# Decay added on TensorE instead of subtracted on VectorE, and the V copy moved to the start of a unit, in a three-layer mixer kernel

## The chip, the cores and the metric

One core of one Trainium2 chip. The time is device microseconds from the first to the last instruction of one launch; lower is better.

## The reference

Three residual layers over a sequence of 512 tokens with 2048 features (batch 1), all in float32. The first mixes an RWKV-7 recurrence, pooling and stick-breaking attention. The second ("even") mixes attention over chunks of 64 tokens with a learned relative bias, and an S5 state-space model with a gated linear unit. The third ("odd") is forgetting attention. What the change touches is the attention of the second and the third layer.

```
# second layer, per head (64 wide): each token sees its chunk and the 8 before it
s = q k^T / sqrt(dh) + bias[rel]        # masked
o = softmax(s) v;   out = o * silu(gate)

# third layer, 16 heads of 128, causal
log_f = log_sigmoid(f_logit + b_forget)       # (tokens, heads)
c     = cumsum(log_f, over tokens)
s     = q k^T / sqrt(dh) + c[query] - c[key]  # keys after the query are masked
o     = softmax(s) v;   out = x + (o * silu(z)) @ w_out
```

The term c[query] is the same for a whole row of scores and drops out of the softmax, so the kernel only subtracts c[key].

## The kernel before

Features lie on partitions, tokens on the free axis: a tile is 128 x 512. Weights come as a stream of tiles of 128 output features, in two halves of 512 KB each. For each half SyncE loads `raw` (L249), ScalarE rounds it to `w_hi` in fp32r (`cast`, L486), GpSimd makes the rest `w_lo` (L2360), and TensorE runs 24 matmuls for it, eight times three products: w_hi x act_hi, w_lo x act_hi, w_hi x act_lo (`gemm`, L288 to L290). The casts stand two tiles ahead of their use, ScalarE does them by hand-written places in its list: `taken(n)` is cast, wait for the gemm of tile n, take it out of PSUM, cast. Engines meet only through semaphores. `Steps` is a semaphore whose increments have names: `V.wait(pe, "kc", u)` makes TensorE wait for VectorE's step kc of unit u.

**Even stage.** Eight units (EV_PAIRS) of two heads. In a unit TensorE runs: scores of both heads (L1638, f32), the two halves of the gemm of the next unit's V tile, transposes of the probabilities (L1650), first half of the next unit's gate tile, probabilities times values (L1659, step "pv"), transposes of the next unit's V (`turn`, L1671), second half of the gate tile. q and k were projected earlier and are loaded from memory (`load_qk`). VectorE adds the bias to the scores in PSUM, takes maxima, scales; ScalarE makes exponentials (L1705) and copies. The copy of the turned V into `ev_v` (L1724, `values`) stands at the end of ScalarE's unit, ahead of `take(u + 1, 1)`, which takes the gate tile out with Silu:

```
if more:
    S.wait(act, "pv", u)
    values(u + 1)
    V.wait(act, "mix", u)
    take(u + 1, 1)
```

The scores of unit u + 1 wait on TensorE for that copy (`ev_copied`).

**Odd stage.** Sixteen units of one head. TensorE: transposes of V (L1436), scores (L1444, f32, four blocks of 128, 256, 384 and 512 keys), gemm of the next unit's q tile, transposes of the probabilities (L1452), gemm of k, probabilities times values (L1462), gemms of v and gate. VectorE in a unit: copies of q and k (L1561 "qc", L1563 "kc"), then, when the scores are there, four subtractions of `at_decay` from them in PSUM (L1569), the causal mask on the diagonal blocks (L1573), maxima (L1576), and after ScalarE's exponentials (L1516) the scaling (L1581). `at_decay` is one head's cumulative sum in all 128 partitions, loaded for each unit by ScalarE's DMA queue (L1537). In the last unit the gemms are those of the output projection, two tiles side by side (`early`, L305 to L307), on tiles that ScalarE copies (`mix_round`, L414) and GpSimd splits (`mix_rest`, L420).

**Between them.** `forget_tensor`, `forget_scalar` and `forget_vector` make the cumulative sum: gemm of the gate tile, log-sigmoid on ScalarE and VectorE, scan on VectorE (L1852). ScalarE then waits for "cum", stores it to memory (`decays`, L1837), waits for the store, and loads the first head's row, before its next cast (L486).

Of the kernel before, what the change touches and what calls it, by code (L numbers as in the profile page):

```python
# [15 lines left out]
F32 = mybir.dt.float32  # L16
# [6 lines left out]
P = 128  # L23
T = 512
# [85 lines left out]
def slots(arena, first, count=1):  # L110

    return arena[:, first * T:(first + count) * T]
# [55 lines left out]
def build_program(nc, stream, x, params, consts, rel_bias, lora, pool_w, s5_b, s5_c, out):  # L168
    with ExitStack() as ctx:
        def sb(name, shape, dt=F32):  # L170
            return ctx.enter_context(nc.sbuf_tensor(name, shape, dt))

        def sem(name):
            return ctx.enter_context(nc.semaphore(name))
# [1204 lines left out]
        at_pt = slots(arena, 11, 3)[:, 0:ZW]  # L1379
        at_bias = slots(arena, 18, 8).rearrange("p (h k) -> p h k", k=256)  # L1380
        at_cmask = slots(arena, 15)[:, 0:P]
        FR = ODD_HEADS
        at_cum = slots(arena, 16)
        at_st = sb("at_st", [P, 3, TB])
        at_decay = slots(arena, 17)
        decays = nc.dram_tensor("decays", (ODD_HEADS, T), F32, kind="Internal").ap()
        decay_stored = sem("decay_stored")
        decay_loaded = sem("decay_loaded")
        at_const = sem("at_const")
        bias_rows = nc.dram_tensor("bias_rows", (16, 384), F32, kind="Internal").ap()  # L1390
        bias_ready = sem("bias_ready")
# [7 lines left out]
        class Attention:  # L1399


            def __init__(self, name, layer, n0, units, heads, shift, tile0, scale):
                self.layer, self.n0, self.units, self.heads, self.shift = layer, n0, units, heads, shift
                self.tile0, self.scale = tile0, scale
                hs = range(heads)
                self.pe = Steps(sem(name + "_pe"), "vt " + " ".join(f"s{h} tp{h} pv{h}" for h in hs))
                self.act = Steps(sem(name + "_act"), "vn " + " ".join(
                    " ".join(f"e{h}_{b}" for b in range(TB)) + f" pt{h}" for h in hs))
                self.dve = Steps(sem(name + "_dve"), "qc kc " + " ".join(
                    " ".join(f"dc{h}_{b}" for b in range(TB)) + f" diag{h} " + " ".join(f"mx{h}_{b}" for b in range(TB)) + f" rec{h} "  # L1410
                    + " ".join(f"sc{h}_{b}" for b in range(TB)) for h in hs) + " mix")

        odd = Attention("od", 2, N_ODD, ODD_HEADS, 1, 28, 0, float(P) ** -0.5)
# [1 line left out]
        def attention_tensor(pe, at):  # L1415
            A, V, S = at.act, at.dve, at.pe
            width = P // at.heads

            def unit(u, more):
                n = u * 4 + at.n0  # L1420
                S.start(u)

                def fill(j):
                    if more:
                        gemm(pe, n + (4 + j), (at.n0 + j) % 2, free=(evac_act, n + (3 + j - at.shift)))

                def early(k0, k1):
                    if not more:
                        if k0 == 0:
                            pe.wait_ge(evac_act, N_OUT3 - at.shift)  # L1430
                        gemm_two(pe, N_OUT3, mix_lo, KT * at.layer, k0=k0, k1=k1)

                A.wait_before(pe, u)
                pe.wait_ge(evac_act, n + (3 - at.shift))
                for b in range(TB):
                    mm = pe.transpose(ps[:, 7, b * P:(b + 1) * P], at_v_in[:, b * P:(b + 1) * P], ident[:])  # L1436
                S.mark(mm, "vt")
                for h in range(at.heads):
                    rows = slice(width * h, width * h + width)
                    V.wait(pe, "kc", u)  # L1440
                    if h:
                        A.wait(pe, "pt0", u)
                    for b in range(TB):
                        mm = pe.matmul(ps[:, 2 + b, 0:(b + 1) * P], at_q[rows, b * P:(b + 1) * P],  # L1444
                                       at_k[rows, 0:(b + 1) * P], start=True, stop=True)
                    S.mark(mm, f"s{h}")
                    fill(2 * h)
                    early(0, 5)
                    V.wait(pe, f"sc{h}_3", u)
                    for kb in range(TB):  # L1450
                        for qb in range(kb, TB):
                            mm = pe.transpose(  # L1452
                                zb[:, ZOFF[kb] + (qb - kb) * P:ZOFF[kb] + (qb - kb + 1) * P],
                                at_p[:, qb, kb * P:(kb + 1) * P], ident[:])
                    S.mark(mm, f"tp{h}")
                    fill(2 * h + 1)
                    early(5, 8)
                    A.wait(pe, f"pt{h}", u)
                    if h == 0:
                        V.wait_before(pe, u)  # L1460
                    for kb in range(TB):
                        mm = pe.matmul(ps[rows, 6, kb * P:T],  # L1462
                                       at_v[:, kb * P + width * h:kb * P + width * h + width],
                                       at_pt[:, ZOFF[kb]:ZOFF[kb] + (TB - kb) * P],
                                       start=kb == 0, stop=kb == TB - 1, skip_group_check=True)
                    S.mark(mm, f"pv{h}")
                fill(2)
                fill(3)
                early(8, KT - 1)
                S.finish()  # L1470

            for j in range(at.heads, 4):
                gemm(pe, at.n0 + j, (at.n0 + j) % 2, free=(evac_act, at.n0 + j - 1 - at.shift))
            unit(0, True)
            with pe.Fori(1, at.units - 1) as u:
                unit(u, True)
            unit(at.units - 1, False)

        def attention_scalar(act, at):
# [14 lines left out]
            def unit(u, more):  # L1494
# [16 lines left out]
                for h in range(at.heads):  # L1511
                    if h:
                        S.wait(act, f"tp{h - 1}", u)
                    for b in range(TB):
# [1 line left out]
                        A.mark(nc.scalar.activation(  # L1516
                            at_p[:, b, 0:(b + 1) * P], ps[:, 2 + b, 0:(b + 1) * P], ACT.Exp,
                            bias=at_st[:, 0, b:b + 1], accum_out=at_st[:, 1, b:b + 1]), f"e{h}_{b}")
                    if more:
                        load_decay(u + 1)  # L1520
                    fill(2 * h)
                    if not more:
                        mix_round(act, range(5, 9))
# [8 lines left out]
                    mix_round(act, range(9, KT - 1))  # L1532
                A.finish()

            def load_decay(u):

                act.dma_start(at_decay, decays[bass.ds(u, 1), :].broadcast_to([P, T])).then_inc(decay_loaded, 16)  # L1537

            act.wait_ge(decay_stored, 16)
            load_decay(0)  # L1540
            for j in range(4):
                take(0, j)
            unit(0, True)
# [4 lines left out]
        def attention_vector(dve, at):  # L1548
# [3 lines left out]
            def unit(u):  # L1552
# [8 lines left out]
                V.mark(nc.vector.tensor_copy(at_q, at_q_in), "qc")  # L1561
                dve.wait_ge(evac_act, u * 4 + (at.n0 + 2 - at.shift))
                V.mark(nc.vector.tensor_copy(at_k, at_k_in), "kc")  # L1563
                for h in range(at.heads):
                    S.wait(dve, f"s{h}", u)
                    dve.wait_ge(decay_loaded, u * 16 + 16)
                    for b in range(TB):
                        rows = ps[:, 2 + b, 0:(b + 1) * P]
                        V.mark(tt(rows, rows, at_decay[:, 0:(b + 1) * P], ALU.subtract), f"dc{h}_{b}")  # L1569
                    V.wait(dve, f"dc{h}_{TB - 1}", u)  # L1570
                    d = psf[:, 2 * T:2 * T + 3 * 640 + P + 512][:, 0:4 * 640].rearrange(
                        "p (b k) -> p b k", b=4)[:, :, 0:P]
                    then(tt(d, d, at_cmask.rearrange("p (a k) -> p a k", a=1).broadcast_to([P, TB, P]),  # L1573
# [11 lines left out]
                V.mark(tt(mix_tile(u + at.tile0), ps[:, 6, :], at_gate, ALU.mult), "mix")  # L1585
                V.finish()

            unit(0)
            with dve.Fori(1, at.units - 1) as u:
                unit(u)  # L1590
# [10 lines left out]
        qk_loaded = [sem("qk_loaded0"), sem("qk_loaded1")]  # L1601
        ev_turned = sem("ev_turned")
        ev_pe = Steps(sem("ev_pe"), "s0 s1 tp0 tp1 pv")
        ev_act = Steps(sem("ev_act"), " ".join(f"e{h}_{b}" for h in range(2) for b in EV_ORDER)
                       + " pt0 pt1")
        ev_copied = sem("ev_copied")
        ev_dve = Steps(sem("ev_dve"), " ".join(
            f"near{h} diag{h} " + " ".join(f"mx{h}_{b}" for b in EV_ORDER) for h in range(2)) + " "
            + " ".join(f"rec{h} " + " ".join(f"sc{h}_{b}" for b in range(TB)) for h in range(2)) + " mix")
# [9 lines left out]
        def even_tensor(pe):  # L1619
            A, V, S = ev_act, ev_dve, ev_pe  # L1620

            def unit(u, j, more):
# [6 lines left out]
                             halves=(h,))  # L1629

                pe.wait_ge(qk_loaded[j], (u - j) * 16 + 32)
                pe.wait_ge(ev_copied, u + 1)
                V.wait_before(pe, u)
                for b in (2, 0, 1, 3):
                    for h in range(2):
# [48 lines left out]
        def even_scalar(act):  # L1684
# [11 lines left out]

            def unit(u, j, more):
                A.start(u)
                if more:
                    load_qk(u + 1, 1 - j)  # L1700
                for h in range(2):
# [10 lines left out]
                    A.mark(nc.scalar.activation(ev_pt[:, h * ZW:(h + 1) * ZW],  # L1712
                                                psf[:, (2 + 3 * h) * T:(2 + 3 * h) * T + ZW], ACT.Copy), f"pt{h}")
                if more:
                    S.wait(act, "pv", u)
                    values(u + 1)
                    V.wait(act, "mix", u)
                    take(u + 1, 1)
                A.finish()

            def values(u):

                act.wait_ge(ev_turned, u + 1)
                nc.scalar.activation(ev_v, ps[:, 7, :], ACT.Copy).then_inc(ev_copied, 1)  # L1724

            for par in range(2):
                act.wait_ge(spilled[par], 16 * 12)
            load_qk(0, 0)
            take(0, 0)
            values(0)  # L1730
            take(0, 1)
            unit(0, 0, True)
            unit(1, 1, True)
# [80 lines left out]
            dve.wait_ge(bias_masked, 1)  # L1814


        fg = Steps(sem("fg"), "y mn n e l ls cum")
        fg_t = [slots(arena, 18 + j)[0:FR, :] for j in range(4)]

        def forget_tensor(pe):  # L1820
            pe.wait_ge(evac_dve, 2 * KT)
# [2 lines left out]
        def forget_scalar(act):  # L1824
# [8 lines left out]
            nc.scalar.activation(fg_t[2], fg_t[2], ACT.Exp).then_inc(fg.sem, 1)  # L1833
            fg.wait(act, "e", 0)
            nc.scalar.activation(fg_t[2], fg_t[2], ACT.Ln, bias=eps[0:FR, 3:4]).then_inc(fg.sem, 1)
            fg.wait(act, "cum", 0)
            act.dma_start(decays, at_cum[0:ODD_HEADS, :]).then_inc(decay_stored, 16)  # L1837

        def forget_vector(dve):

# [11 lines left out]
            nc.vector.tensor_tensor_scan(at_cum[0:FR, :], fg_t[3], fg_t[1], 0.0, ALU.mult,  # L1852
                                         ALU.add).then_inc(fg.sem, 1)
            fg.wait(dve, "cum", 0)

# [694 lines left out]
```

## Time and profile before

| what | value |
|---|---|
| median of 3 runs | 3388.64 us (3387.22 to 3389.13) |
| the profiled execution | 3389.13 us |
| its span, first to last instruction | 3387.1 us |
| granted TensorE clock, mean | 0.972 |
| busy: TensorE, VectorE, ScalarE, GpSimd | 3169.4, 1319.4, 1237.8, 1404.7 us |
| even stage, units 0 to 7 | about 1882 to 2109 us |
| forgetting gate | about 2391 to 2405 us |
| odd stage, units 0 to 15 | about 2431 to 3193 us |

Busy time of TensorE counts matmuls; weight loads ("PEld") overlap them. Matmuls are pipelined: a projection matmul is listed with 0.39 us, but the next one starts 0.23 later. An f32 matmul is two instructions in the trace.

### The profile page before, as it was taken

Reading aid. Unit: us, or ns where it says so; the run is one execution under the profiler, and the core shown is the slowest. Engines: PE = TensorE matmul, PEld = TensorE weight load, DVE = VectorE, ACT = ScalarE, POOL = GpSimd, SP = SyncE. Lnnn points to the kernel's source line nnn. Section 1 sums busy time; section 2 is a strip of 40 time slices with the busy share of each in tenths; the row PEclk is TensorE's granted clock in tenths of the full one; section 3 lists DMA queues with packets and bytes.
Section 4 is the critical chain, followed back from the end, with each engine's and each line's share of the span. In section 5 each row is a group of like instructions: output and inputs, shape, how many; then the busy total and the mean of one; then the engine's idle time right before and its main releaser. Section 6 shows DMA issues by size and latency. Waiting matters only on the chain.

```text
span 3387.1 us, 47071 instructions
## 1 busy us (share of the span) xinstructions
PE 3169.4 (94%) x17966; PEld 2423.5 (72%) x17966; DVE 1319.4 (39%) x1709; ACT 1237.8 (37%) x1675; POOL 1404.7 (41%) x677
## 2 busy tenths in 40 slices
PE   6999999889999988799999898898999999999998
PEld 5777777767777866455555676787788888888786
DVE  4555555333323142898885333412311111111112
ACT  4333333234544222343442444322333333333322
POOL 2222221423335454777783332254533333333542
PEclk9999999999999999899999998899999999999999
DMA  4211110222212423112221322243222222222242
GB/s 166 71 52 52 52 52 26 91 66 81 68 63 84 155 95 111 51 63 72 67 72 54 120 86 92 67 158 124 83 93 90 89 90 90 88 92 93 78 131 102
DMA packets 95331, 290.25 MB, mean 86 GB/s; under 512 B 10048, under 2 KB 14432, under 8 KB 94704
## 3 DMA queue, kind: packets, MB, share of 16 engines
q1 hardware_dynamic: 64512, 233.14, 21.7%
q10 hardware_dynamic: 30704, 55.43, 4.8%
q8 instruction: 90, 1.47, 0.2%
q14 instruction: 25, 0.20, 0.0%
HBM read 265.40 MB, written 23.13 MB: 85 GB/s over the span
## 4 chain that ended last, share of the span: by engine, by line
PE 65%; issue 19%; POOL 6%; DVE 4%; ACT 3%; PEld 1%; DMA 1%; PEldq 0%; ACTq 0%; POOLq 0%; DVEq 0%; SPq 0%
PE ps L288 16%; PE ps L290 16%; PE ps L289 16%; POOL w_lo L2360 5%; PE ps L1933 2%; PE ps L675 2%; PE ps L677 2%; PE ps L676 2%; POOL act_lo L474 1%; PE ps L1925 1%; PE ps L1444 1%; PE ps L1462 1%; PE ps L724 1%; PE ps L1659 1%; PE ps L1650 1%
## 5 line engine op out<-in xcount | busy, mean ns | idle before, releaser
L2360 POOL TENSOR_TENSOR w_lo<-raw,w_hi 128x1024 fp32r<-128x1024 f32 x442 | 1077.7, 2440 | 1867.5 <-ACT w_hi L486 1866.0
L288 PE MATMUL ps<-act_hi,w_hi 128*128 128x512 f32 x2624 | 1043.6, 398 | 37.5 <-POOL w_lo L2360 23.8
L290 PE MATMUL ps<-act_lo,w_hi 128*128 128x512 f32 x2624 | 1026.5, 391 | 0.0
L289 PE MATMUL ps<-act_hi,w_lo 128*128 128x512 f32 x2624 | 1025.9, 391 | 0.0
L486 ACT ACTIVATE w_hi<-raw 128x1024 fp32r<-128x1024 f32 x442 | 466.2, 1055 | 707.0 <-PE ps L290 354.0
L288 PEld LDWEIGHTS ps<-act_hi,w_hi 128*128 128x128 f32 x2624 | 495.8, 189 | 178.2 <-issue 71.4
L289 PEld LDWEIGHTS ps<-act_hi,w_lo 128*128 128x128 f32 x2624 | 496.1, 189 | 104.5 <-issue 4.3
L290 PEld LDWEIGHTS ps<-act_lo,w_hi 128*128 128x128 f32 x2624 | 495.2, 189 | 105.0
L360 DVE TENSOR_TENSOR mix<-ps,arena 128x512 f32 (+1 forms) x48 | 33.1, 692 | 439.5 <-PE ps L290 403.3
L675 PE MATMUL ps<-act_hi,w_hi 128*128 128x512 f32 x384 | 156.6, 408 | 13.9 <-ACT arena L764 13.9
L1569 DVE TENSOR_TENSOR ps<-ps,arena 128x128 f32<-128x128 f32 (+1 forms) x64 | 27.1, 492 | 347.4 <-PE ps L1444 347.4
L960 PE MATMUL ps<-act_hi,w_hi 128*128 128x512 f32 x352 | 156.0, 443 | 0.0
L677 PE MATMUL ps<-act_lo,w_hi 128*128 128x512 f32 x384 | 150.3, 391 | 0.0
L676 PE MATMUL ps<-act_hi,w_lo 128*128 128x512 f32 x384 | 150.2, 391 | 0.0
L962 PE MATMUL ps<-act_lo,w_hi 128*128 128x512 f32 x352 | 138.2, 393 | 0.0
L961 PE MATMUL ps<-act_hi,w_lo 128*128 128x512 f32 x352 | 137.9, 392 | 0.0
L1933 PE MATMUL ps<-arena 128*32 128x512 f32 x256 | 117.2, 601 | 16.0 <-ACT arena L2024 11.5
L1585 DVE TENSOR_TENSOR mix<-ps,arena 128x512 f32 (+1 forms) x16 | 11.1, 692 | 287.9 <-PE ps L1462 287.9
L305 PE MATMUL ps<-act_hi,w_hi 128*128 128x512 f32 x192 | 81.8, 426 | 33.7 <-POOL act_lo L474 17.7
L380 ACT ACTIVATE arena<-mix 128x512 f32 (+1 forms) x48 | 30.3, 631 | 224.4 <-DVE mix L360 224.3
L971 PEld LDWEIGHTS ps<-arena 64*64 64x64 f32 x2688 | 83.0, 135 | 16.7 <-ACT arena L1189 11.3
L675 PEld LDWEIGHTS ps<-act_hi,w_hi 128*128 128x128 f32 x384 | 72.5, 189 | 31.3 <-issue 17.0
(352 smaller groups left out, 4043.2 us busy)
## 6 DMA issues: line engine op xcount, KB each, us to landing
raw<-stream SPq DMA_DIRECT2D x442, 512.0 KB, 3.5
arena<-residual ACTq DMA_DIRECT2D x48, 256.0 KB, 2.7
residual<-mix ACTq DMA_DIRECT2D x32, 256.0 KB, 2.1
mix<-x ACTq DMA_DIRECT2D x4, 1024.0 KB, 9.7
residual<-arena ACTq DMA_DIRECT2D x4, 1024.0 KB, 6.3
kept_qk<-mix ACTq DMA_DIRECT2D x16, 256.0 KB, 2.0
arena<-kept_qk ACTq DMA_DIRECT2D x16, 256.0 KB, 3.6
arena<-decays ACTq DMA_DIRECT2D x16, 256.0 KB, 3.2
```

The source lines that it names most:

```text
L288: pe.matmul(dst, w_hi[:, slot, j, :], act_hi[:, kt, :], start=first, stop=False)
L289: pe.matmul(dst, w_lo[:, slot, j, :], act_hi[:, kt, :], start=False, stop=False)
L290: mm = pe.matmul(dst, w_hi[:, slot, j, :], act_lo[:, kt, :], start=False, stop=last)
L486: nc.scalar.activation(w_hi[:, s, :, :], src[:, s % 2, :, :], ACT.Copy).then_inc(cast_done, 1)
L675: self.pe.matmul(dst, w_hi[:, slot, j, :], act_hi[:, kt, :], start=kt == 0, stop=False)
L676: self.pe.matmul(dst, w_lo[:, slot, j, :], act_hi[:, kt, :], start=False, stop=False)
L677: mm = self.pe.matmul(dst, w_hi[:, slot, j, :], act_lo[:, kt, :], start=False, stop=kt == KT - 1)
L960: pe.matmul(dst, w_hi[:, slot, kt % HK, :], act_hi[:, kt, :], start=kt == 0, stop=False)
L961: pe.matmul(dst, w_lo[:, slot, kt % HK, :], act_hi[:, kt, :], start=False, stop=False)
L962: mm = pe.matmul(dst, w_hi[:, slot, kt % HK, :], act_lo[:, kt, :], start=False, stop=kt == KT - 1)
L1933: mm = pe.matmul(ps[32 * k:32 * k + 32, 6, :], s5_cs[:, e * P + 32 * k:e * P + 32 * k + 32], s5_x[j], start=j == 0, stop=j == 3, skip_grou ...
L2360: nc.gpsimd.tensor_tensor(w_lo[:, s, :, :], src[:, s % 2, :, :], w_hi[:, s, :, :].bitcast(F32), ALU.subtract).then_inc(split_done, 1)
```

## The change

Four parts.

1. The decay of the odd stage goes from VectorE to TensorE. The cumulative sum is kept as a rounded part (`hi`, partitions 0 to 31 of `at_cum`) and the rest (partitions 32 to 63). For each unit VectorE makes `at_ncum`: `at_cum` times minus one, with all partitions but the two of this head zeroed by a column of the identity (`pick`). Behind each of the four score matmuls a second one, `ones_r` (64 x 128 ones) times `at_ncum`, fp32r, 64 rows deep, adds minus the decay of the keys to every row of the scores in PSUM. TensorE waits for step "nc" in place of "kc". The four subtractions of a unit, their wait, the store of `decays` and the sixteen broadcast loads go.
2. The gate's operations run on 64 partitions (FR) where they ran on 16; VectorE gets six small operations more at the end of `forget_vector`.
3. ScalarE no longer waits for "cum", the store and its landing before its next cast.
4. In the even stage the copy of V goes from the end of a ScalarE unit to the start of the next one, behind `take(u + 1, 1)` and ahead of `load_qk`. It is a step of `ev_act` now ("vn"), and the scores wait for that.

```diff
@@ odd stage
-        FR = ODD_HEADS
+        FR = 64
-        at_decay = slots(arena, 17)
-        decays = nc.dram_tensor("decays", (ODD_HEADS, T), F32, kind="Internal").ap()
+        at_pick = sb("at_pick", [FR, 16])
+        ones_r = sb("ones_r", [FR, P], F32R)
+        at_ncum = sb("at_ncum", [FR, T], F32R)
...
-                    V.wait(pe, "kc", u)
+                    V.wait(pe, "nc", u)
...
-                        mm = pe.matmul(ps[:, 2 + b, 0:(b + 1) * P], at_q[rows, b * P:(b + 1) * P],
-                                       at_k[rows, 0:(b + 1) * P], start=True, stop=True)
+                        dst = ps[:, 2 + b, 0:(b + 1) * P]
+                        pe.matmul(dst, at_q[rows, b * P:(b + 1) * P], at_k[rows, 0:(b + 1) * P],
+                                  start=True, stop=False)
+                        mm = pe.matmul(dst, ones_r[:], at_ncum[0:FR, 0:(b + 1) * P], start=False, stop=True)
...
-                    if more:
-                        load_decay(u + 1)
...
-            act.wait_ge(decay_stored, 16)
-            load_decay(0)
...
+                then(ts(at_ncum[0:FR, :], at_cum[0:FR, :], pick(u), -1.0, ALU.mult, ALU.mult), "nc")
...
-                    dve.wait_ge(decay_loaded, u * 16 + 16)
-                    for b in range(TB):
-                        rows = ps[:, 2 + b, 0:(b + 1) * P]
-                        V.mark(tt(rows, rows, at_decay[:, 0:(b + 1) * P], ALU.subtract), f"dc{h}_{b}")
-                    V.wait(dve, f"dc{h}_{TB - 1}", u)
@@ even stage
-                pe.wait_ge(ev_copied, u + 1)
+                A.wait(pe, "vn", u)
...
                 A.start(u)
+                act.wait_ge(ev_turned, u + 1)
+                if not (isinstance(u, int) and u == 0):
+                    S.wait(act, "pv", u - 1)
+                A.mark(nc.scalar.activation(ev_v, ps[:, 7, :], ACT.Copy), "vn")
                 if more:
                     load_qk(u + 1, 1 - j)
...
                 if more:
-                    S.wait(act, "pv", u)
-                    values(u + 1)
                     V.wait(act, "mix", u)
                     take(u + 1, 1)
...
-            values(0)
@@ forgetting gate
-            fg.wait(act, "cum", 0)
-            act.dma_start(decays, at_cum[0:ODD_HEADS, :]).then_inc(decay_stored, 16)
...
             fg.wait(dve, "cum", 0)
+            low = slice(32, FR)
+            nc.vector.tensor_copy(fg_hi, at_cum[0:FR, :]).then_inc(fg.sem, 1)
+            fg.wait(dve, "hi", 0)
+            nc.vector.tensor_tensor(at_cum[low, :], at_cum[low, :], fg_hi[low, :].bitcast(F32),
+                                    ALU.subtract).then_inc(fg.sem, 1)
+            nc.vector.tensor_copy(at_cum[0:32, :], fg_hi[0:32, :].bitcast(F32)).then_inc(fg.sem, 1)
+            nc.vector.tensor_copy(at_pick[0:32, :], ident[0:32, 0:16])
+            nc.vector.tensor_copy(at_pick[low, :], ident[low, 32:48])
+            nc.vector.tensor_copy(ones_r[:], ones[0:FR, :]).then_inc(fg.sem, 1)
+            fg.wait(dve, "pick", 0)
```

## Rows read from the trace of the kernel before

**Rows 1.** The page: busy time by engine, and the lines of the chain that ended last.
```profile
PE 3169.4 (94%) x17966; PEld 2423.5 (72%) x17966; DVE 1319.4 (39%) x1709; ACT 1237.8 (37%) x1675; POOL 1404.7 (41%) x677
...
PE ps L288 16%; PE ps L290 16%; PE ps L289 16%; POOL w_lo L2360 5%; PE ps L1933 2%; PE ps L675 2%; PE ps L677 2%; PE ps L676 2%; POOL act_lo L474 1%; PE ps L1925 1%; PE ps L1444 1%; PE ps L1462 1%; PE ps L724 1%; PE ps L1659 1%; PE ps L1650 1%
```

**Rows 2.** Busy time by stretch: even, odd, last unit; columns as its first line names.
```profile
core 0: us, PE busy (x) PEld busy (x) DVE busy (x) ACT busy (x) POOL busy (x), PEclk, DMA share, GB/s
...
1885.00:2091.00 206.00, 206.00 (x1064) 159.24 (x1064) 78.27 (x161) 104.42 (x191) 67.95 (x29) 1.00 0.28 90
...
2431.00:3172.00 741.00, 741.00 (x3327) 602.25 (x3326) 117.19 (x255) 251.42 (x360) 287.08 (x120) 1.00 0.29 90
...
3174.00:3179.00 5.00, 2.21 (x9) 1.11 (x8) 3.70 (x9) 4.97 (x11) 4.75 (x3) 1.00 0.23 67
```

**Rows 3.** Timeline, a boundary of even units: start us, us, engine, line, operation, [idle before].
```profile
1965.86 0.60 ACT L1724 ACTIVATE arena<-ps 128x512 f32<-128x512 f32 x1 [6.76 <-PE ps L1671]
...
1970.91 0.39 PE L290 MATMUL ps<-act_lo,w_hi 128*128 128x512 f32 x1
...
1971.23 2.43 PE L1638 MATMUL ps<-arena 64*128 64x384 f32 x16
1971.34 0.60 ACT L1690 ACTIVATE arena<-ps 128x512 f32<-128x512 f32 x1 [2.59 <-PE ps L290]
...
1971.83 1.05 ACT L486 ACTIVATE w_hi<-raw 128x1024 fp32r<-128x1024 f32 x1
...
1985.32 1.05 ACT L486 ACTIVATE w_hi<-raw 128x1024 fp32r<-128x1024 f32 x1
1986.27 2.36 ACT L1712 ACTIVATE arena<-ps 128x1280 f32<-128x1280 f32 x2
```

**Rows 4.** Timeline, start of the first even unit.
```profile
1881.91 0.60 ACT L1724 ACTIVATE arena<-ps 128x512 f32<-128x512 f32 x1 [14.20 <-PE ps L1671]
...
1882.65 2.43 PE L1638 MATMUL ps<-arena 64*128 64x384 f32 x16 [0.78 <-ACT arena L1724]
1883.47 1.28 ACT L1690 ACT_TABLE_LOAD   x1
```

**Rows 5.** Chain that ended last, an odd unit: start us, us, what (times).
```profile
2678.00 0.44 PE ps L1436 x4
2678.44 2.16 PE ps L1444 x8
...
2682.87 0.23 PE ps L289
```

**Rows 6.** Timeline, the same odd unit.
```profile
2658.29 0.42 DVE L1563 COPY arena<-arena 128x512 f32<-128x512 f32 x1
2680.73 1.70 DVE L1569 TENSOR_TENSOR ps<-ps,arena 128x128 f32<-128x128 f32 x4 [22.02 <-PE ps L1444]
...
2685.94 1.28 DVE L1581 TENSOR_SCALAR arena<-arena,at_st 128x128 f32<-128x128 f32 x4
...
2691.52 0.60 ACT L1488 ACTIVATE arena<-ps 128x512 f32<-128x512 f32 x1 [4.38 <-PE ps L290]
```

**Rows 7.** Timeline behind the forgetting gate, ScalarE and TensorE.
```profile
2404.98 1.06 ACT L486 ACTIVATE w_hi<-raw 128x1024 fp32r<-128x1024 f32 x1 [4.06 <-DMA decays<-arena]
...
2407.51 0.39 PE L290 MATMUL ps<-act_lo,w_hi 128*128 128x512 f32 x1
2408.65 0.47 PE L288 MATMUL ps<-act_hi,w_hi 128*128 128x512 f32 x1 [0.75 <-POOL w_lo L2360]
```

**Rows 8.** Timeline, TensorE in the last odd unit.
```profile
3177.99 0.47 PE L305 MATMUL ps<-act_hi,w_hi 128*128 128x512 f32 x1 [2.79 <-POOL act_lo L420]
...
3185.85 1.31 PE L1452 MATMUL ps<-ident,arena 128*128 128x128 f32 x10 [0.81 <-DVE arena L1581]
```

**Rows 9.** Timeline, TensorE behind an idle time in the first layer.
```profile
1045.63 0.47 PE L305 MATMUL ps<-act_hi,w_hi 128*128 128x512 f32 x1 [3.03 <-POOL act_lo L420]
...
1048.30 0.63 PE L307 MATMUL ps<-act_lo,w_hi 128*128 128x512 f32 x1
1048.72 0.63 PE L305 MATMUL ps<-act_hi,w_hi 128*128 128x512 f32 x1
```

More of the change, by code:

```diff
@@ L1381, in build_program @@
         at_cmask = slots(arena, 15)[:, 0:P]
-        FR = ODD_HEADS
+        FR = 64
         at_cum = slots(arena, 16)
         at_st = sb("at_st", [P, 3, TB])
-        at_decay = slots(arena, 17)
-        decays = nc.dram_tensor("decays", (ODD_HEADS, T), F32, kind="Internal").ap()
-        decay_stored = sem("decay_stored")
-        decay_loaded = sem("decay_loaded")
+        at_pick = sb("at_pick", [FR, 16])
+        ones_r = sb("ones_r", [FR, P], F32R)
+        at_ncum = sb("at_ncum", [FR, T], F32R)
         at_const = sem("at_const")
@@ L1408, in __init__ @@
                     " ".join(f"e{h}_{b}" for b in range(TB)) + f" pt{h}" for h in hs))
-                self.dve = Steps(sem(name + "_dve"), "qc kc " + " ".join(
-                    " ".join(f"dc{h}_{b}" for b in range(TB)) + f" diag{h} " + " ".join(f"mx{h}_{b}" for b in range(TB)) + f" rec{h} "
+                self.dve = Steps(sem(name + "_dve"), "qc kc nc " + " ".join(
+                    f"diag{h} " + " ".join(f"mx{h}_{b}" for b in range(TB)) + f" rec{h} "
                     + " ".join(f"sc{h}_{b}" for b in range(TB)) for h in hs) + " mix")
@@ L1533, in unit @@
                 A.finish()
-            def load_decay(u):
-                act.dma_start(at_decay, decays[bass.ds(u, 1), :].broadcast_to([P, T])).then_inc(decay_loaded, 16)
-            act.wait_ge(decay_stored, 16)
-            load_decay(0)
             for j in range(4):
@@ L1586, in unit, with pick @@
                 V.finish()
+            def pick(u):
+                return at_pick[:, bass.ds(u, 1)] if not isinstance(u, int) else at_pick[:, u:u + 1]
             unit(0)
@@ L1603, in build_program @@
         ev_pe = Steps(sem("ev_pe"), "s0 s1 tp0 tp1 pv")
-        ev_act = Steps(sem("ev_act"), " ".join(f"e{h}_{b}" for h in range(2) for b in EV_ORDER)
+        ev_act = Steps(sem("ev_act"), "vn " + " ".join(f"e{h}_{b}" for h in range(2) for b in EV_ORDER)
                        + " pt0 pt1")
-        ev_copied = sem("ev_copied")
         ev_dve = Steps(sem("ev_dve"), " ".join(
@@ L1719, in unit @@
                 A.finish()
-            def values(u):
-                act.wait_ge(ev_turned, u + 1)
-                nc.scalar.activation(ev_v, ps[:, 7, :], ACT.Copy).then_inc(ev_copied, 1)
             for par in range(2):
@@ L1814, in bias_vector @@
             dve.wait_ge(bias_masked, 1)
-        fg = Steps(sem("fg"), "y mn n e l ls cum")
+        fg = Steps(sem("fg"), "y mn n e l ls cum hi lo hic pick")
         fg_t = [slots(arena, 18 + j)[0:FR, :] for j in range(4)]
+        fg_hi = at_ncum[:]
         def forget_tensor(pe):
```

## The prediction

> **What bounds the kernel now.** I read the page first: TensorE is busy for 94% of the span, no other engine for more than 41%, and the chain that ended last is mostly TensorE with the three lines of the projection matmuls in front [rows 1]. That is an average over stages, so I asked for busy time by stage. In the two stages that the change touches, TensorE is busy in every microsecond: 206.00 of 206 in the chunked attention (the "even" stage) and 741.00 of 741 in the first fifteen units of the forgetting attention (the "odd" stage), at the full granted clock [rows 2]. So in both, whatever lengthens TensorE's own list of work, or makes it wait, goes straight into the time, and whatever VectorE or ScalarE is spared is worth something only where TensorE waits for them. The timelines of one unit boundary of each stage say where that is.
>
> **Even stage: the copy of V moves behind the gate.** The edit looks like bookkeeping, but it moves one ScalarE instruction past three others. Before, ScalarE copies the turned V (L1724) as soon as the transposes are there, at 1965.86, and only then takes the gate tile: cast, wait for the second half of the gate's projection, Silu, cast. The second half of that projection ends on TensorE at about 1971.3, and the scores of the next unit (L1638) follow it at once, at 1971.23 by their start, because their copy has long been made [rows 3]. After, the copy is the first instruction of the next unit, so it stands in ScalarE's queue behind that Silu and its cast, and TensorE's scores wait for it ("vn"). Queued behind the waiting scores on TensorE is everything: the next two gemm halves, which nothing fills in for.
>
> The cost of one boundary, from its rows [rows 3]: Silu starts 1971.34, cast 1971.83. An instruction behind such a cast starts 0.95 later (cast 1985.32, copy of the probabilities 1986.27), so the copy starts 1972.78, takes 0.60 and ends 1973.38. From the end of the same copy to the scores, when these did wait for it, took 0.14 (1881.91 + 0.60 to 1882.65) [rows 4]. Scores at 1973.52 in place of 1971.23: 2.29 us. Nothing gives it back, as all later steps of a unit are relative to the scores, and TensorE has no other wait in the unit to absorb it. The two loads of q and k are issued behind the copy too, but serve the unit after. Of eight units (EV_PAIRS) seven have such a boundary ahead of them: 7 x 2.29 = **+16.0 us**. The one ahead of unit 0 costs nothing: there ScalarE sits idle 14.20 us before the copy, and cast, table load, Silu and cast (1.05 + 1.28 + 0.60 + 1.05 = 4.0) fit in it [rows 3, 4]; the copy still starts when the transposes end. If that cover were gone it would cost the same 4.0 once. Bounds for one boundary: 2.1 (start of Silu to end of copy less the overlaps) and 2.9 (the step from cast to copy a whole cast, and half a microsecond for the loop's branch in every boundary, which no row shows here); 14.7 to 20 in all.
>
> **Odd stage: what goes.** Four VectorE subtractions per unit go (1.70 for the four), and sixteen loads of 256 KB broadcast rows. They are worth nothing in units 0 to 14: they run beside the gemm that TensorE has between scores and transposes. VectorE's whole chain goes from 2680.73 to 2687.22 (2685.94 + 1.28), while that gemm ends only at 2691.5, when ScalarE takes its tile: 4.3 us of slack [rows 6]. In the last unit TensorE waits 0.81 for the scaled probabilities [rows 8], but ScalarE's exponentials there stand behind five copies of mixed tiles and a table load, in the timeline without idle time ahead of them, and not behind VectorE's maxima, so that this wait stays too. Bounds for it: nothing and 0.81.
>
> **Odd stage: what comes.** Four matmuls per unit on TensorE, 64 rows deep, f32r, over 128, 256, 384 and 512 columns, each behind its score matmul in the same bank. The f32 score matmuls are two instructions each and take 2.16 for the 1280 columns [rows 5]. The trace holds no f32r matmul under 512 columns. Those of 512 (the projections) step 0.23 apart. By columns that is 0.23, 0.17, 0.12 and 0.06; the last is lifted to 0.11, the step of the 128-column transposes, as each matmul brings its own weights [rows 5]. Sum 0.63 per unit. I see no price for changing between the two kinds: the step from the last f32 matmul to the second projection matmul is used up by their own columns. Bounds: 0.53 (0.06 for the smallest, and steps rounded down) and 2.16 (paced like f32, the nearest other row); I take 0.63, because the operands are of the kind that runs at 0.23. 15 x 0.63 = **+9.5 us**. The sixteenth unit hides it: TensorE idles 2.79 there right behind the scores, for the split of the mixed tiles on GpSimd, whose pace ScalarE's copies set [rows 8].
>
> By the Trainium skill (TensorE: Matmul & The Clock Gate, "Back-to-back issue gap") a warm matmul of N columns steps N/2.4 + 2.5 ns, which would make the four an estimated 0.54 us and the fifteen units 8.1; the trace's 0.23 at 512 columns is near its 0.216. In "Why this matters for your kernels" the same page says that a single matmul of few rows takes as long as one of 128, so that the depth of 64 would save nothing; no row here has a lone one to compare.
>
> The new product on VectorE ("nc"), for which the scores wait in place of "kc", is one 64x512 operation behind a copy that ends 2658.71, 19 us ahead of the scores at 2678.44 [rows 5, 6]; in unit 0 two projection tiles of TensorE lie between. Free; without the cover some 0.7 per unit, a copy like L1724 being 0.60.
>
> **Start of the odd stage.** ScalarE no longer waits for the cumulative sum, its store and the first broadcast load. It was done with the logarithm at 2400.92 (2404.98 less 4.06 idle), but cast weights again only at 2404.98. GpSimd's split followed, and TensorE, due at 2407.74 (2407.51 + 0.23), started the next half at 2408.65 [rows 7]. Casting 4 us earlier removes that wait: **-0.9 us**, no more, since the trace has no other wait of TensorE from there up to the scores, and no less, as 4 is more than 0.9. VectorE's six new small operations (some 3 us at about 0.6 each, by L1724's size) run beside three projection tiles. Going from 16 to 64 partitions changes no duration, as the columns stay the same.
>
> **Sum.** 16.0 + 9.5 - 0.9 = +24.6. The profiled execution took 3389.13 and the median is 3388.64, 0.5 less; nothing of the sum scales with that, so 3388.64 + 24.6 = **3413.2 us**, +0.73%. About 0.2%, 6.8 us, is what a measurement of this kernel can tell from no change.
>
> **Rivals.**
> - *TensorE cools at each even boundary.* For: once, after 3.03 us of idle, eight of the matmuls that followed stepped 0.42 to 0.43 in place of 0.23, 1.6 us lost [rows 9]. Against: an idle 2.79 with the clock at 1.00 around it [rows 2, 8]. Mine is 2.3. 7 x 1.6 = 11 more: 3424.
> - *The added matmuls run at the f32 pace.* Then 15 x 2.16 = 32.4 in place of 9.5: 3436. Against: the type.
> - *The even boundary costs nothing*, because something that I overlook lets the copy through before the Silu. Then only 9.5 - 0.9: 3397.2. Against: one engine runs its list in order, and the copy was moved behind.
> - *On the other side: VectorE's chain sets the pace of the odd unit.* If TensorE waited for the scaled probabilities, 1.70 would come back in each of sixteen units, 27.2 in all, against 24.6 spent: 3386.0, not slower. It decides from the point where the chain behind the scores outlasts the gemm: 6.5 us (2680.73 to 2687.22) against 10.8 now (to 2691.52) [rows 6], and 741.00 busy of 741 says that it never does [rows 2].
>
> **Chances.** My sum 0.80, cooling 0.06, f32 pace 0.05, free boundary 0.06, VectorE's chain 0.03. From these: slower by over 0.2% 0.95, within 0.2% 0.04, faster 0.01. Bounds of the likeliest case: low 14.7 + 8.0 - 0.9 - 0.8 = 21.0, high 20 + 12.8 (0.85 a unit, four matmuls that each take one and a half times their share) = 32, so 3410 to 3421. The range goes on to the cooling case at 3424 and a little under and over: 3406 to 3427. The f32 pace and the free boundary stay outside.
>
> **What would show it.** Even stage: TensorE's scores waiting for ScalarE's copy seven times, some 2 us each, and a unit longer by the same; clock at 1.00. Odd stage: TensorE still busy throughout, the new line four times a unit with steps of 0.11 to 0.23, a unit longer by 0.6. Start of odd: no wait for w_lo before the second half. I am wrong if the scores of the even stage start as before, if the new matmuls step 0.4 at 512 columns, or if steps of 0.43 follow the new stall.

## The result, and the profile after

| | before | changed |
|---|---|---|
| median | 3387.93 us (3380.06 to 3389.13, 4 runs) | 3440.58 us (3437.58 to 3444.15, 4 runs) |
| ratio | | 1.0161 (0.95 interval 1.0143 to 1.0177) |
| profiled execution, its span | 3389.13, 3387.1 us | 3437.08, 3435.2 us |

The change makes the kernel slower by 52.65 us. I had forecast 24.6 more, 3413.2 us, with 3427 as the upper end. The sign was right, the size was less than half of what came, and the time lies outside the range.

Where it went, by the starts of TensorE's instructions in the two profiled executions:

| stretch | before | after | more | forecast |
|---|---|---|---|---|
| up to the first even unit | 1881.22 | 1874.29 | -6.9 | 0 |
| even units 0 to 7, up to the next gemm | 237.84 | 258.83 | +21.0 | +16.0 |
| up to the gate tile | 276.26 | 275.96 | -0.3 | 0 |
| gate tile to the first odd unit | 35.19 | 34.09 | -1.1 | -0.9 |
| odd units 0 to 14 | 741.91 | 774.61 | +32.7 | +9.5 |
| last odd unit to the end | 214.57 | 217.38 | +2.8 | 0 |

The first line is not the change's: no instruction differs there, and the kernels below, all with the same code in it, scatter from 1874 to 1881 us. The last line holds the sixteenth odd unit, which the change does touch, but +2.8 is no more than its scatter: `e1_even_only` below, whose code from there to the end is that of before, takes 217.0 in it where before takes 214.6. Two terms carry the error: the odd units by far, the even units a little.

The page after (compare [rows 1]): TensorE's share is a percent lower, its busy time 35 us higher.

```profile
PE 3204.3 (93%) x18030; PEld 2431.6 (71%) x18030; DVE 1304.5 (38%) x1667; ACT 1238.6 (36%) x1675; POOL 1404.5 (41%) x677
```

One boundary of even units after, which answers to [rows 3], in the timeline:

```profile
1936.64 0.39 PE L290 MATMUL ps<-act_lo,w_hi 128*128 128x512 f32 x1
1937.07 0.60 ACT L1681 ACTIVATE arena<-ps 128x512 f32<-128x512 f32 x1 [2.96 <-PE ps L290]
...
1937.56 1.05 ACT L486 ACTIVATE w_hi<-raw 128x1024 fp32r<-128x1024 f32 x1
...
1938.51 0.59 ACT L1693 ACTIVATE arena<-ps 128x512 f32<-128x512 f32 x1
...
1939.23 1.02 PE L1629 MATMUL ps<-arena 64*128 64x384 f32 x6 [2.20 <-ACT arena L1693]
```

Silu, cast, copy of V, scores: each step as summed (0.49, 0.95, 0.59 and 0.13). TensorE idles 2.20.

The scores of one odd unit after, which answer to [rows 5, 6]. In the operand column "64*128" is rows times columns of the weights; an f32 matmul is two instructions (x2).

```profile
2600.05 0.91 PE L1444 MATMUL ps<-arena 128*128 128x384 f32 x2
...
2600.89 0.18 PEld L1446 LDWEIGHTS ps<-at_ncum,ones_r 64*128 64x128 f32 x1 [0.55 <-issue]
2600.89 0.44 PE L1446 MATMUL ps<-at_ncum,ones_r 64*128 64x384 f32 x1
2601.26 0.30 PEld L1444 LDWEIGHTS ps<-arena 128*128 128x128 f32 x2 [0.19 <-issue]
2601.26 1.13 PE L1444 MATMUL ps<-arena 128*128 128x512 f32 x2
2602.32 0.18 PEld L1446 LDWEIGHTS ps<-at_ncum,ones_r 64*128 64x128 f32 x1 [0.76 <-issue]
2602.32 0.49 PE L1446 MATMUL ps<-at_ncum,ones_r 64*128 64x512 f32 x1
...
2602.74 0.19 PEld L288 LDWEIGHTS ps<-act_hi,w_hi 128*128 128x128 f32 x1 [0.24 <-issue]
2602.74 0.50 PE L288 MATMUL ps<-act_hi,w_hi 128*128 128x512 f32 x1
```

Read the steps from one start to the next. The added matmul of 512 columns takes 0.42 up to the next one (2602.32 to 2602.74), where projection matmuls of as many columns step 0.23. And ahead of it, two f32 instructions that took 0.86 take 1.06 (2601.26 to 2602.32). Each of the four weight loads at 2600.89, 2601.26, 2602.32 and 2602.74 begins only when the columns of the matmul before it are through; none runs ahead, under that matmul. TensorE has no listed idle time in any of this. Unit after unit this is 2.18 us (774.61 less 741.91, by 15) in place of my 0.63.

### The profile page after: what moved, and what is told of

Its sections match the earlier page's. It is cut to its first block, busy times and chain, and to the rows that moved or that the text cites. A ratio compares the mean times of both kernels' runs of the same rounds, so it can differ in the third digit from the quotient of the medians.

```text
span 3435.2 us, 47112 instructions
## 1 busy us (share of the span) xinstructions
PE 3204.3 (93%) x18030; PEld 2431.6 (71%) x18030; DVE 1304.5 (38%) x1667; ACT 1238.6 (36%) x1675; POOL 1404.5 (41%) x677
## 4 chain that ended last, share of the span: by engine, by line
PE 66%; issue 19%; POOL 6%; DVE 4%; ACT 3%; PEld 1%; DMA 1%; PEldq 0%; ACTq 0%; POOLq 0%; DVEq 0%; SPq 0%
PE ps L288 16%; PE ps L290 16%; PE ps L289 16%; POOL w_lo L2357 4%; PE ps L1930 2%; PE ps L675 2%; PE ps L677 2%; PE ps L676 2%; POOL act_lo L474 1%; PE ps L1922 1%; PE ps L1444 1%; PE ps L1463 1%; PE ps L724 1%; PE ps L1629 1%; PE ps L1446 1%
## 5 line engine op out<-in xcount | busy, mean ns | idle before, releaser
L288 PE MATMUL ps<-act_hi,w_hi 128*128 128x512 f32 x2624 | 1040.0, 396 | 36.8 <-POOL w_lo L2357 22.7
L290 PE MATMUL ps<-act_lo,w_hi 128*128 128x512 f32 x2624 | 1026.7, 391 | 0.0
L288 PEld LDWEIGHTS ps<-act_hi,w_hi 128*128 128x128 f32 x2624 | 496.2, 189 | 179.9 <-issue 71.4
L290 PEld LDWEIGHTS ps<-act_lo,w_hi 128*128 128x128 f32 x2624 | 495.6, 189 | 105.4
L1562 DVE TENSOR_TENSOR ps<-ps,arena 128x512 f32<-128x512 f32 x16 | 11.2, 700 | 371.3 <-PE ps L1446 371.3
```

Source lines behind the costliest of these rows:

```text
L288: pe.matmul(dst, w_hi[:, slot, j, :], act_hi[:, kt, :], start=first, stop=False)
L290: mm = pe.matmul(dst, w_hi[:, slot, j, :], act_lo[:, kt, :], start=False, stop=last)
```

## The experiments

All compare with runs of the kernel before on the same chip. "Unit" is the time from one unit's first TensorE instruction to the next one's, in the profiled execution: for odd units the first and the last of 15 steps in the rows of one line (2430.5 to 3172.4 before), 49.46 us before and 51.64 after.

**The two parts alone.** `e1_even_only` is before with part 4 of the diff, `e2_odd_only` before with the other parts.

> The even part alone on the kernel before: the copy of V behind the gate's Silu and cast, nothing of the odd stage. If the two parts only add up, seven waits of TensorE of about 2.3 us in the even stage (16 us) and behind some of them, three of seven in the changed kernel, a stretch of half clock worth 1.6 us each: 16 to 27 us over before, the odd units at 49.46 us. Rival, that the even part costs only its stall: 16 us and full clock in the even stage. Rival, that the loss is made in the odd stage alone: no change.

> The odd part alone (added matmuls, gate on 64 partitions, ScalarE not waiting for the sum), with the even stage of before. The unit of the changed kernel is 2.19 us longer than before, so 15 x 2.19 - 1.1 = 32 us over before. What I forecast (0.63 a unit) would be 8.5 us. If the even part's stall had slowed the odd units too, they fall under 51.6 us.

Measured: the even part 3408.44 against 3388.16 (ratio 1.0058, 1.0041 to 1.0075), 20.3 us; the odd part 3420.38 (1.0095, 1.0078 to 1.0112), 32.2 us. Together 52.5, the whole of the change. The odd unit is 51.64 in the second and 49.46 in the first, so neither disturbs the other. In the even part the seven unit steps are 31.79, 31.78, 31.78, 33.47, 33.44, 31.75 and 33.37, where before had 29.53 seven times: 2.25 for the stall in each, and about 1.65 more in three. What the three have is a stretch of half clock (1.2 GHz in place of 2.4). It shows in this row of the even part alone; behind the same 2.20 of idle time the sixteen score matmuls take 4.12 in place of 2.43 [rows 3], and the granted clock from 1975.4 to 1978.6 us is 0.50:

```profile
1974.79 4.12 PE L1637 MATMUL ps<-arena 64*128 64x384 f32 x16 [2.20 <-ACT arena L1701]
```

**Rows or type?** The added matmul differs from its neighbours in two ways, 64 rows among 128 and fp32r among f32. `e3_full_rows` is the odd part with 128 rows:

```diff
-        FR = 64
+        FR = P
...
-            low = slice(32, FR)
+            low = slice(32, 64)
...
+            nc.vector.tensor_copy(at_pick[64:P, :], ident[64:P, 0:16])
```

> The odd part alone, with the added matmuls on all 128 partitions in place of 64 (the other 64 multiply by zero). Theory A: what costs is the change of the number of rows between two neighbours on TensorE, 128 to 64 and back, since the weights of the next one are then not loaded beside the running one. Then the exposed loads go and an odd unit is 49.46 + 0.6 = 50.1 us, the whole 8 to 9 us over before. Theory B: what costs is the change between f32 and fp32r, whatever the rows. Then the unit stays at 51.6 us and the whole at 32 us over before.

`e6_add_f32` keeps 64 rows and changes the type:

```diff
-        ones_r = sb("ones_r", [FR, P], F32R)
-        at_ncum = sb("at_ncum", [FR, T], F32R)
+        ones_r = sb("ones_r", [FR, P])
+        at_ncum = sb("at_ncum", [FR, T])
```

> The odd part alone, 64 rows, with the added matmuls in f32 (two instructions, 2.16 us by their columns) in place of fp32r. If the 1.55 us of a unit that the full-row kernel saved belong to the change of rows alone, they are there here as well: a unit of 49.46 + 2.1 + 1.6 = 53.1 to 53.3 us. If the change of rows costs only between an f32 and an fp32r matmul, the unit is 51.6 us.

Measured: with full rows the unit is 50.09 us (0.63 over before), the whole 3395.76 against 3388.16, ratio 1.0022 (1.0013 to 1.0032), 7.6 us. With f32 and 64 rows the unit is 53.18, 3.72 over before: 2.16 for columns and 1.56 on top. There is one execution of it, 3445.59, 58.4 over the median of before; 15 x 3.72 - 1.1 is 54.7. So theory A holds and B falls: 1.55 us a unit are for having 64 rows among 128, with either type. The same place in the full-row kernel:

```profile
2626.93 1.02 PE L1444 MATMUL ps<-arena 128*128 128x512 f32 x2
2627.36 0.19 PEld L1446 LDWEIGHTS ps<-at_ncum,ones_r 128*128 128x128 f32 x1 [0.24 <-issue]
2627.38 0.80 PE L1446 MATMUL ps<-at_ncum,ones_r 128*128 128x512 f32 x1
2627.78 0.19 PEld L288 LDWEIGHTS ps<-act_hi,w_hi 128*128 128x128 f32 x1 [0.24 <-issue]
2628.01 0.40 PE L288 MATMUL ps<-act_hi,w_hi 128*128 128x512 f32 x1
```

The load of the added weights is at 2627.36, when the second half of the f32 pair has just begun, and the load for L288 0.23 ahead of its matmul. (The added matmul's own row begins beside its load here too, at 2627.38, but lasts 0.80: it holds the wait for the pair's columns. So it is the steps that tell, not whether the two rows begin together.) From 2626.93 to 2628.01 all three instructions of 512 columns take 1.08: 0.43, 0.43 and 0.23, by columns alone. Multiplying 64 rows of zeros made each unit 1.55 us shorter.

**How often the rows change.** `e4_grouped` is the odd part with the four score matmuls first and the four added ones behind them:

```diff
                     for b in range(TB):
-                        dst = ps[:, 2 + b, 0:(b + 1) * P]
-                        pe.matmul(dst, at_q[rows, b * P:(b + 1) * P], at_k[rows, 0:(b + 1) * P],
-                                  start=True, stop=False)
-                        mm = pe.matmul(dst, ones_r[:], at_ncum[0:FR, 0:(b + 1) * P], start=False, stop=True)
+                        pe.matmul(ps[:, 2 + b, 0:(b + 1) * P], at_q[rows, b * P:(b + 1) * P],
+                                  at_k[rows, 0:(b + 1) * P], start=True, stop=False)
+                    for b in range(TB):
+                        mm = pe.matmul(ps[:, 2 + b, 0:(b + 1) * P], ones_r[:],
+                                       at_ncum[0:FR, 0:(b + 1) * P], start=False, stop=True)
```

> The odd part alone, with the four score matmuls first and the four added ones of 64 rows behind them, so that there is one change to 64 rows and one back, in place of four and four. Both theories of a cost per change (rows or type) say 0.53 for the columns, 0.4 for one pair of changes, and a little where a weight load is longer than a short matmul: an odd unit of 50.4 to 50.6 us, 14 to 17 us over before. Theory C: a 64-row matmul is slow in itself, by its columns or its load: then the unit stays at 51.6 us.

Measured: unit 50.51 us, 1.05 over before and inside the band; the whole 3399.91, ratio 1.0039 (1.0025 to 1.0053), 11.8 us with an interval from 8.5 to 18, in which the 14 to 17 that I had written lie. Theory C falls with it: among themselves the 64-row matmuls run at full pace, four loads in 0.52 and four matmuls in 0.91.

```profile
2632.73 0.52 PEld L1446 LDWEIGHTS ps<-at_ncum,ones_r 64*128 64x128 f32 x4 [0.76 <-issue]
2632.74 0.91 PE L1446 MATMUL ps<-at_ncum,ones_r 64*128 64x128 f32 x4
2633.57 0.19 PEld L288 LDWEIGHTS ps<-act_hi,w_hi 128*128 128x128 f32 x1 [0.31 <-issue]
2633.57 0.50 PE L288 MATMUL ps<-act_hi,w_hi 128*128 128x512 f32 x1
```

One change of rows and one back cost 1.05 - 0.63 = 0.42 us, four of each 1.55.

**The length of the stall.** In `e5_copy_before_cast` (on before) the copy of V stands between Silu and the last cast; in `e8b_longer_stall` (on the even part) two more copies stand ahead of it. A first form of the latter, whose three copies wrote one tile with nothing to order them, gave no time.

> The kernel before, with the copy of V between the gate's Silu and the cast behind it: one step of 0.95 us less than in the even part. If the stall of TensorE is what ScalarE has ahead of the copy, it is 2.3 less 0.95, 1.35 us at each of seven boundaries, 9.4 us. If half clock follows only a longer idle time, there is none in units 0 to 7 and the whole is 9 us over before; if it follows any idle time, two to four stretches of 1.6 us come on top, 13 to 16 us.

> The even part alone, with two more copies of the same tile (to slots that are free) on ScalarE ahead of the copy of V. Each takes about 0.5 us there, so TensorE's stall goes from 2.3 to 3.3 us at each of seven boundaries: 7 us over the even part alone, a unit without half clock at 32.8 us, if the clock behaves the same (three boundaries with 1.6 us more). If half clock becomes likelier with the length of the idle time, it follows more of the seven boundaries, up to all: up to 7 us more on top.

| kernel | idle at a boundary | unit step without half clock | boundaries with half clock | over before |
|---|---|---|---|---|
| `e5_copy_before_cast` | 1.22 to 1.25 | 30.82 | 0 of 7 | 8.0 us (ratio 1.0026, 1.0016 to 1.0037) |
| `e1_even_only` | 2.2 | 31.78 | 3 of 7 | 20.3 us |
| `e8b_longer_stall` | 3.2 | none | 7 of 7 | 38.5 us (ratio 1.0118, 1.0101 to 1.0135) |

Granted clock from 1900 to 2100 us (columns as in [rows 2]) in the kernels with 1.2, 2.2 and 3.2 us of idle time: 1.00, 0.97, 0.95.

```profile
1900.00:2100.00 200.00, 186.92 (x966) 143.56 (x962) 72.09 (x149) 96.05 (x176) 62.09 (x26) 1.00 0.27 84
```
```profile
1900.00:2100.00 200.00, 186.87 (x941) 141.79 (x940) 67.77 (x139) 88.88 (x163) 57.24 (x24) 0.97 0.26 79
```
```profile
1900.00:2100.00 200.00, 181.03 (x875) 136.26 (x874) 66.19 (x138) 90.28 (x170) 54.22 (x23) 0.95 0.25 77
```

The stall is what ScalarE has ahead of the copy, as expected: one cast less takes 0.95 off each step. And half clock came behind more of the boundaries as the stall grew, none, three and then all seven, each time for some 1.6 us. This is one profiled execution of each kernel, with boundaries at even distances, so the counts are not independent draws and give no probability. The 38.5 us of `e8b_longer_stall` (34 to 46 by its interval) are over the 34 (20.3 + 7 + 7) that I had written as the most. Part of this is unit 0, which I had left out: the two copies stand ahead of it too, TensorE idles 1.75 there in place of 0.78, and half clock follows (granted 0.50 from 1878 to 1884 us), so that the first step is 35.64 where the other six are 34.3 to 34.5. Which boundaries are hit at 2.2 us does not depend on the odd stage: the changed kernel and the even part alone have the same three.

**The gain alone.** `e7_early_cast` is before with ScalarE's order changed at the start of the odd stage:

```diff
-            fg.wait(act, "cum", 0)
-            act.dma_start(decays, at_cum[0:ODD_HEADS, :]).then_inc(decay_stored, 16)
...
-            act.wait_ge(decay_stored, 16)
-            load_decay(0)
-            for j in range(4):
-                take(0, j)
+            take(0, 0)
+            take(0, 1)
+            fg.wait(act, "cum", 0)
+            act.dma_start(decays, at_cum[0:ODD_HEADS, :]).then_inc(decay_stored, 16)
+            take(0, 2)
+            act.wait_ge(decay_stored, 16)
+            load_decay(0)
+            take(0, 3)
```

> The kernel before with one edit: ScalarE takes the first q and k tiles of the odd stage before it waits for the cumulative sum, and stores and loads the decay rows between the later tiles. The changed kernel gained 1.1 us at this place. If this is all of its gain, and the wait for the store costs nothing at its new place, this is 1 us under before, which the timing can hardly tell; TensorE starts the first odd scores 1.1 us earlier behind its restart at the gate tile. Rival: the waits, now in front of the casts of the v and gate tiles, hold these up and the millisecond is as long as before or longer.

Measured: from the gate tile to the first odd unit 34.06 in place of 35.19, so the 1.1 us are gained. The whole is 3387.75 against 3387.23, ratio 1.0003 (0.9994 to 1.0012): as forecast, too little to be told from no change. No version here beats the kernel before by a measurable amount.

## Why the prediction was wrong, step by step

- **The bound.** Right. TensorE is busy for 773.00 of 773 us of the odd units after too, so each addition to its list was paid in full, and the 25 us of VectorE's work in [rows 6] that went bought nothing. The rival in which VectorE's chain sets the pace gave nothing back. The six new operations of VectorE behind the gate took 6.2 us (2416.70 to 2422.89), not 3, and the first product for `at_ncum` 2.61; as TensorE waited for none of it, this cost nothing.
- **The even boundary, 2.29 us.** Right: 2.25 a boundary, with the copy's place as its cause (e1, e5). The step is the same in all seven, so the half microsecond for a branch in my upper bound, for which I had no row, is not there. Unit 0 cost nothing, as said.
- **Cooling.** This I had as a rival at 0.06 with all seven boundaries. It came in three of seven, 1.6 us each as priced, 5 us in all. The two rows that I weighed it by, one idle time of 3.03 with half clock behind it and one of 2.79 without, show that at such lengths either can follow; I took 2.3 for safe because it was shorter than both. The row without was one draw. Four of the kernels have the last odd unit of before, with the same idle time ahead of the same matmul (2.78 to 2.80). Over the 5 us that begin 0.15 behind the end of this idle time the granted clock is 1.00 in before and `e5_copy_before_cast`, but 0.66 in `e1_even_only` and 0.72 in `e7_early_cast`. `e1_even_only`:

```profile
3195.99 0.47 PE L305 MATMUL ps<-act_hi,w_hi 128*128 128x512 f32 x1 [2.79 <-POOL act_lo L420]
...
3197.59 0.63 PE L305 MATMUL ps<-act_hi,w_hi 128*128 128x512 f32 x1
3198.01 0.63 PE L306 MATMUL ps<-act_hi,w_lo 128*128 128x512 f32 x1
```

- **The added matmuls, 0.63 us.** The step that failed. "I see no price for changing between the two kinds" looked at the type, fp32r behind f32, and this holds (e3). It did not ask about the other difference, the 64 rows, though this stood in the diff. The price per unit was 2.18: 0.63 for columns, as summed, and 1.55 for four changes of rows and four back, 0.19 for each of the eight. 15 x 1.55 = 23 us is most of what the forecast lacked. My range ended its own case at 0.85 a unit, and the f32 pace that I kept outside as a rival, 2.16, happens to be as large, but it is not what happened: with 128 rows the same fp32r matmuls took 0.63 (e3), and in f32 they added 3.72 (e6). Of my three signs of being wrong two came, the step of 0.4 at 512 columns and the slower pace behind the new stall.
- **The trace of before had it.** The even scores are 64 rows deep. From their last f32 instruction of 512 columns to the second projection matmul behind it is 0.86 (1973.07 to 1973.93), 0.20 more than from the last instruction of the 128-row scores of the odd stage (2680.00 to 2680.67):

```profile
1973.07 0.60 PE L1638 MATMUL ps<-arena 64*128 64x512 f32 x2
1973.59 0.19 PEld L288 LDWEIGHTS ps<-act_hi,w_hi 128*128 128x128 f32 x1 [0.76 <-issue]
...
1973.93 0.39 PE L289 MATMUL ps<-act_hi,w_lo 128*128 128x512 f32 x1
```
```profile
2680.00 0.59 PE L1444 MATMUL ps<-arena 128*128 128x512 f32 x1
2680.01 0.19 PEld L288 LDWEIGHTS ps<-act_hi,w_hi 128*128 128x128 f32 x1 [0.24 <-issue]
...
2680.67 0.39 PE L289 MATMUL ps<-act_hi,w_lo 128*128 128x512 f32 x1
```

  The load at 2680.01 runs under the last score instruction, the one at 1973.59 waits until it is through. The way in shows in [rows 3] too: from L290 to the scores is 0.32 (1970.91 to 1971.23) in place of 0.23. I gave no row of PEld, as loads overlap matmuls; here they do not. At 0.20 for each of eight changes, an estimate from these rows, the range would have held 2.2 a unit.
- **The sentences from the Trainium skill.** "Back-to-back issue gap" of TensorE: Matmul & The Clock Gate gave an estimated 0.54 for the four; they took 0.63 with full rows (e3) and 2.18 with 64. Its rule that a matmul of few rows takes as long as one of 128 is borne out for the matmul itself, at full pace among its like in `e4_grouped`, but not for its place among 128-row neighbours, where the four took 1.55 longer. The same page, "LDWEIGHTS (loading the stationary operand)", puts a load at columns / 1.2 ns, about 107 ns for 128. This trace agrees: behind an exposed load the first f32 instruction takes 0.54 up to the second (2601.26 to 2601.80) where its columns take 0.43. Eight such loads are 0.9 of the 1.55. The rest passes before the load begins: from 2601.80 to 2602.32 is 0.52, again for 0.43 of columns.

```profile
2601.80 0.59 PE L1444 MATMUL ps<-arena 128*128 128x512 f32 x1
```

- **Start and last unit.** Right: -1.1 for -0.9, and the wait for w_lo ahead of the second half [rows 7] is gone. (In `e4_grouped` the stretch is 35.65 us long without that wait, behind a restart that it ran more slowly.) The sixteenth unit hides its added matmuls. TensorE's idle time behind its scores went from 2.79 [rows 8] to 0.85, and the wait for the scaled probabilities stayed (0.81, now 0.78):

```profile
3223.34 0.47 PE L305 MATMUL ps<-act_hi,w_hi 128*128 128x512 f32 x1 [0.85 <-POOL act_lo L420]
...
3231.20 0.98 PE L1453 MATMUL ps<-ident,arena 128*128 128x128 f32 x7 [0.78 <-DVE arena L1570]
```

With both terms as measured, 21.0 + 32.7 - 1.1 = 52.6, beside 52.65 between the medians. The two profiled spans differ by 48.1 only, as the first stretch was 6.9 shorter after the change.

It is not the number of rows alone. The trace of before has more blocks whose weights have another shape than the projections' 128*128. From L290 to the first matmul of such a block, without idle time and at full clock, is 0.32 each time where it is 0.23 to a block of 128*128 (2677.60 to 2677.83): for 64*128 and 32*128, but also for 128*64, with all rows and half the columns (7 of 7 for each of the three).

```profile
1431.97 0.39 PE L290 MATMUL ps<-act_lo,w_hi 128*128 128x512 f32 x1
1432.29 0.69 PE L1925 MATMUL ps<-arena 32*128 32x512 f32 x1
```
```profile
1962.55 0.39 PE L290 MATMUL ps<-act_lo,w_hi 128*128 128x512 f32 x1
1962.87 0.65 PE L1659 MATMUL ps<-arena 128*64 128x512 f32 x2
```

What stays open: why a change of shape keeps the next load back. No run varied the columns of the added weights, and none used 96 or 32 rows for them. Nor was it tried to have the even scores at 128 rows.

## What to carry to other kernels

When a small matmul is put between large ones, price its neighbours: if its number of rows differs from theirs, the weight loads on both sides no longer run ahead, 0.4 us here for each change and return. Padding with rows of zeros bought all of it back here (1.55 of 1.55 us a unit), grouping the small ones most of it (1.13). Work taken from an engine that nobody waits for is worth nothing, and work added to the one that never idles is paid in full. A copy that another engine waits for belongs ahead of everything in its engine's list that waits longer than it does; and where a loop makes TensorE idle for two or three microseconds in each round, a slower stretch behind some of them belongs in the sum, not among the remote cases (three of seven boundaries at 2.2 us and seven of seven at 3.2 here, in one execution each).

## What the runs showed that I had not expected

Up to the first even unit the two profiled executions differ by 7 us with no instruction changed, far more than the whole forecast gain of part 3. The difference goes with the granted clock from 110 to 480 us, in the recurrence of the first layer, 0.98 before and 1.00 after (columns as in [rows 2]); 0.02 of 370 us is 7, and in the same 370 us TensorE got through 4865 matmuls in place of 4673.

```profile
110.00:480.00 370.00, 354.15 (x4673) 276.70 (x4671) 220.55 (x276) 128.67 (x171) 85.11 (x35) 0.98 0.17 52
```
```profile
110.00:480.00 370.00, 353.64 (x4865) 276.75 (x4863) 224.84 (x283) 129.43 (x172) 85.07 (x35) 1.00 0.17 52
```

The timed runs of the kernel before spread over 3380.06 to 3393.18 us, as much as two such differences. A difference of a few microseconds between two spans says nothing here; the length of a unit, the same to 0.03 us in fifteen repetitions, tells a tenth.
